# A hybrid trunk step: loads, waits, first expert choice and the start of the rows' turns rearranged in the opening

## The diff under test

- The first chunk is loaded as two halves with a semaphore each. Loads of constants, LayerNorm rows, x tiles 1 and 2 and the table of rows, which stood behind the prefetched chunks (the table: on the ScalarE queue at the start), are issued one small group after each further chunk.
- The first `v` product waits for x quarter by quarter and for the two halves of its chunk.
- ScalarE runs one Sqrt on a constant ahead of its first work.
- In `out`, each transpose for the channel mixer stands after the first half of the next column chunk; the first two query blocks do six of their eight products (`q head`) around the last transpose.
- The first head's experts 1 to 7 are taken from the sums of the eight best keys of each side, in routing part 1 (before: from the 16x16 sums, in part 7).
- The cut moves from the scores of keys 8 to 11 to those of 4 to 7: `q` 8 to 11 and their scores go into the items' turns.
- In the planner a late `exp` or `recip` no longer needs credit.

```diff
+            if n == 0 and h == 0 and c:
+                quarter("ffn", c - 1, ("add", 0, c - 1, 0))
...
-        for q in range(4) if n == 0 else ():
-            if q == c - 1 or q == c == 3:
-                quarter("ffn", q, ("add", 0, q, 0))
+        if n == 0 and c == 3:
+            out.append(("PE", ("q head", 0), 1.4, [("xT read", 0, "ffn", 0, 2)]))
+            quarter("ffn", 3, ("add", 0, 3, 0))
+            out.append(("PE", ("q head", 1), 1.4, [("xT read", 0, "ffn", 0, 2)]))
...
-    cut = [k for _, k, _, _ in first].index(("s read", 0, 0, 8, 4)) + 1
+    cut = [k for _, k, _, _ in first].index(("s read", 0, 0, 4, 4)) + 1
...
-                if mine and mine[-1][0][1][0] in ("exp", "recip") and p > due(mine[-1][0][1]) + 3:
+                late = bool(mine) and mine[-1][0][1][0] in ("exp", "recip") and p > due(mine[-1][0][1]) + 3
+                if late:
                     mine = mine[::-1]
...
-                if not mine or credit[e] <= 0.1 and not hurry and not tied:
+                if not mine or credit[e] <= 0.1 and not (hurry or tied or late):
                     break
...
-            for n in range(PREFETCHED):
+            for half in range(2):
+                ks = slice(4 * half, 4 * half + 4)
+                sp.dma_start(place_of(0)[0][:, ks, :], w_chunks[0][:, ks, :]
+                             ).then_inc((first_half_landed, place_of(0)[1])[half], 16)
+            for n in range(1, PREFETCHED):
                 load_chunk(n)
-            for row in range(2):
-                sp.dma_start(ln_full[:, row, :], (ln_gain, ln_bias)[row].partition_broadcast(P)).then_inc(ln_landed, 16)
...
+            def small(i):
+
+                if i < 2:
+                    sp.dma_start(ln_full[:, i, :], (ln_gain, ln_bias)[i].partition_broadcast(P)).then_inc(ln_landed, 16)
+                elif i < 6:
...
+                        sp.dma_start(dst, src).then_inc(const_landed, 16)
+                elif i == 6:
...
+                elif i < 9:
+                    for b in range(4 * (i - 7), 4 * (i - 6)):
+                        sp.dma_start(ws2[SS * b:SS * b + SS, :, :], w_s[0:SS, :, 0:SS]).then_inc(ws2_landed, 16)
+                elif i == 9:
...
+                elif i == 10:
+                    sp.dma_start(table, rows).then_inc(rows_landed, 16)
 
             for n in range(PREFETCHED, PASS_CHUNK0[2]):
                 load_chunk(n)
+                small(n - PREFETCHED)
...
                     for kk in range(KD):
+                        if (c, t) == (0, 0) and kk % 2 == 0:
+
+                            scalar_has_read(("xT", 0, "mix", 0, kk // 2))
+                            if kk == 0:
+                                pe.wait_ge(first_half_landed, 16)
+                            elif kk == 4:
+                                chunk(n, c)
...
-                    blocks(n, "q", b, xT, WIDTH[n])
+                    blocks(n, "q", b, xT, WIDTH[n], range(6, KD) if n == 0 and b < 2 else range(KD))
+                elif kind == "q head":
+
+                    if k[1] == 0:
+                        scalar_has_read(("xT", 0, "ffn", 0, 2))
+                    blocks(0, "q", k[1], xT, WIDTH[0], range(6))
...
-            act.dma_start(table, rows).then_inc(rows_landed, 16)
+
+            act.wait_ge(step, 2)
+            nc.scalar.activation(warm[:, :], eps[0:1, 0:1], ACT.Sqrt)
...
+                        V.tensor_copy(tif[:, 0:2, 0:8], ti[:, 0:2, 0:8])
+                        grid = pick[:, 0:4, :].rearrange("p a b -> p (a b)")
+                        V.tensor_tensor(grid.rearrange("p (a b) -> p a b", b=8),
+                                        tv[:, 0, 0:8].unsqueeze(2).to_broadcast([P, 8, 8]),
+                                        tv[:, 1:2, 0:8].to_broadcast([P, 8, 8]), ALU.add)
...
+                        V.max(cv[:, 0, 0:8], grid)
...
+                        V.max_index(ci[:, 0, 0:8], cv[:, 0, 0:8], grid)
...
+                        experts(0, 8, 8).then_inc(hastened, 1)
...
                     places(both, 0)
-                    if hasty:
-                        experts(0, 8).then_inc(hastened, 1)
```

More of the change, by code:

```diff
@@ L580, in trunk @@
         half_landed, gains_landed, ffn_gain_landed = sem("half_landed"), sem("gains_landed"), sem("ffn_gain_landed")
+        first_half_landed = sem("first_half_landed")
         rstd_ready, first_normed = sem("rstd_ready"), sem("first_normed")
@@ L664, in _ @@
             sp.dma_start(x[0][:, 512:D], x_tok[0:P, 512:D]).then_inc(x_landed[0], 16)
-            for n in range(PREFETCHED):
-                load_chunk(n)
-            for row in range(2):
-                sp.dma_start(ln_full[:, row, :], (ln_gain, ln_bias)[row].partition_broadcast(P)).then_inc(ln_landed, 16)
[L669 to L681, removed]
+            for half in range(2):
+                ks = slice(4 * half, 4 * half + 4)
+                sp.dma_start(place_of(0)[0][:, ks, :], w_chunks[0][:, ks, :]
+                             ).then_inc((first_half_landed, place_of(0)[1])[half], 16)
@@ new lines, in _ @@
+            for n in range(1, PREFETCHED):
+                load_chunk(n)
+            def small(i):
+                if i < 2:
+                    sp.dma_start(ln_full[:, i, :], (ln_gain, ln_bias)[i].partition_broadcast(P)).then_inc(ln_landed, 16)
+                elif i < 6:
+                    for dst, src in (
+                        (tril[:, :], tril_c), (smask[:, :, :], smask_c), (wsm[:, :, :], w_s),
+                        (bias[:, :], b_s), (iota[:, :], iota_c), (fold[:, :], fold_c),
+                        (convw[:, :, :], conv_w), (state[:, :, :, :], conv_state),
+                    )[2 * i - 4:2 * i - 2]:
+                        sp.dma_start(dst, src).then_inc(const_landed, 16)
+                elif i == 6:
+                    sp.dma_start(all_biases, b_s[0:GROUPS, :].rearrange("a b -> (a b)").partition_broadcast(P)
+                                 ).then_inc(bias_landed, 16)
+                elif i < 9:
+                    for b in range(4 * (i - 7), 4 * (i - 6)):
+                        sp.dma_start(ws2[SS * b:SS * b + SS, :, :], w_s[0:SS, :, 0:SS]).then_inc(ws2_landed, 16)
+                elif i == 9:
+                    sp.dma_start(ffn_gain, rows[GAIN_ROW["ffn", 0]].partition_broadcast(P)).then_inc(ffn_gain_landed, 16)
+                    for t in (1, 2):
+                        sp.dma_start(x[t][0:ROWS[t], :], x_tok[COL[t]:COL[t] + ROWS[t], :]).then_inc(x_landed[t], 16)
+                elif i == 10:
+                    sp.dma_start(table, rows).then_inc(rows_landed, 16)
@@ L768, in weigh, with blocks @@
                 mm.then_inc(v_tensor, 1)
-            def blocks(n, name, b, act, cols):
+            def blocks(n, name, b, act, cols, ks=range(KD)):
                 w = chunk(n, {"u": 8, "bch": 0, "q": 24 if n < 2 else 16}[name] + b // 2)
                 key, j = (name, n, b), b % 2
-                open_group(key)
-                for k in range(KD):
+                if 0 in ks:
+                    open_group(key)
+                for k in ks:
                     mm = nc.tensor.matmul(bank(key, WIDTH[n]), w[:, k, j * P:(j + 1) * P], act[:, k, 0:cols],
                                           start=(k == 0), stop=(k == KD - 1))
-                mm.then_inc(group_done, 1)
+                if KD - 1 in ks:
+                    mm.then_inc(group_done, 1)
             def quarter_sums(key, at, act, w, start, stop):
@@ L813, in do @@
                     n = 0 if t == 0 else 1
-                    w = chunk(n, c)
-                    if c == 0:
-                        scalar_has_read(("xT", 0, "mix", t, 1 if t else 3))
+                    w = chunk(n, c) if n or c else place_of(0)[0]
+                    if c == 0 and t == 1:
+                        scalar_has_read(("xT", 0, "mix", t, 1))
                     open_group(k)
                     for kk in range(KD):
+                        if (c, t) == (0, 0) and kk % 2 == 0:
[4 more added lines that the diff above has]
+                                chunk(n, c)
                         mm = nc.tensor.matmul(bank(k, WCOLS, ROWS[t]), (xT if t else raw_T)[:, kk, 0:ROWS[t]],
@@ L1202, in places, with experts @@
                     return dve.drain()
-                def experts(lo, hi):
+                def experts(lo, hi, w):
                     n = hi - lo
-                    V.tensor_single_scalar(cpos[:, 0:1, 0, lo:hi], ci[:, 0:1, lo:hi], 4, ALU.logical_shift_right)
-                    V.tensor_single_scalar(cpos[:, 0:1, 1, lo:hi], ci[:, 0:1, lo:hi], TOPK - 1, ALU.bitwise_and)
+                    V.tensor_single_scalar(cpos[:, 0:1, 0, lo:hi], ci[:, 0:1, lo:hi], w.bit_length() - 1,
+                                           ALU.logical_shift_right)
+                    V.tensor_single_scalar(cpos[:, 0:1, 1, lo:hi], ci[:, 0:1, lo:hi], w - 1, ALU.bitwise_and)
                     dve.drain()
@@ L1211, in experts @@
                     dve.drain()
```

(22 more changed lines are left out.)

## What the kernel has to compute

```python
def peer_block(xb):                               # 8 heads, 128 keys per side
    q = (xb @ w_query).reshape(T, HEADS, 2, 128)
    s = einsum('thpd,hpkd->thpk', q, sub_keys)
    sv, si = top_k(s, 16)                         # 16 best keys of each side
    cand = sv[:, :, 0, :, None] + sv[:, :, 1, None, :]
    cv, ci = top_k(cand.reshape(T, HEADS, 256), 16)
    idx = take(si[:, :, 0], ci // 16) * 128 + take(si[:, :, 1], ci % 16)
    g = softmax(cv)
    a = gelu(einsum('thkd,td->thk', expert_u[idx], xb))
    return einsum('thk,thkd->td', g * a, expert_v[idx])

for i in range(2):
    x = x + mixer_i(rms_norm(x, norm_mix[i]))
    x = x + peer(rms_norm(x, norm_ffn[i]))
y = rms_norm(x, norm_final)
```

## Baseline

| what | value |
|---|---|
| time, median of 3 runs | 1756.32 us (1755.81 to 1758.99) |
| profiled execution, its own time | 1755.09 us |
| span of the profiled execution | 1753.3 us |
| busy: TensorE, VectorE, ScalarE, GpSimd | 76%, 62%, 38%, 36% |
| mean granted TensorE clock | 0.811 |
| bytes moved by DMA | 719.43 MB, mean 410 GB/s |
| of it the indirect gathers | 604.02 MB |

### Profiler output for the unedited kernel

One profiled execution on the slowest core, in us unless ns is written; L12 is line 12 of the kernel. 1 busy time (PEld: TensorE's weight loads), 2 busy tenths in 40 slices (PEclk: granted clock), 3 DMA queues, 4 the chain that ended last, 5 costly groups with the idle time before them and its releaser, 6 DMA issues.

```text
span 1753.3 us, 23627 instructions
## 1 busy us (share of the span) xinstructions
PE 1323.9 (76%) x8378; PEld 638.9 (36%) x8378; DVE 1082.8 (62%) x2636; ACT 659.9 (38%) x2139; POOL 626.8 (36%) x580
## 2 busy tenths in 40 slices
PE   8999998998868777886654688687896666766634
PEld 6995554654535433441110255244441111111100
DVE  1358578555755566556677756677567766666454
ACT  2125444234434223343443533336343433433343
POOL 0014333333333223333343443343344444434442
PEclk9999998998989978987655699898886766666755
DMA  9979999999999999999999999999999999999997
GB/s 346 412 328 403 410 421 421 421 421 421 408 422 421 421 420 421 421 419 421 422 411 421 395 421 421 421 420 414 421 397 419 421 421 421 421 421 416 422 410 301
DMA packets 101478, 719.43 MB, mean 410 GB/s; under 512 B 12272, under 2 KB 13040, under 8 KB 14416
## 3 DMA queue, kind: packets, MB, share of 16 engines
q0 software_dynamic: 82944, 604.02, 83.3%
q1 hardware_dynamic: 17616, 113.17, 15.8%
q10 hardware_dynamic: 800, 0.74, 0.1%
HBM read 716.36 MB, written 1.52 MB: 409 GB/s over the span
## 4 chain that ended last, share of the span: by engine, by line
DMA 52%; PE 28%; DVE 6%; ACT 6%; issue 3%; SPq 2%; POOL 1%; DVEq 0%; ACTq 0%; POOLq 0%
DMA uvring<-expert_uv_dram,idx 51%; PE psum L764 11%; PE psum L775 8%; DVE uvring L1485 5%; PE psum L931 4%; ACT diag L1102 1%; PE psum L819 1%; ACT wgt L1098 1%; POOL uvring L717 1%; DMA wring<-w_chunks_dram 1%; SPq L674 1%; ACT a_gelu L1090 1%; ACT L1090 1%; PE psum L952 1%; PE psum L783 1%
## 5 line engine op out<-in xcount | busy, mean ns | idle before, releaser
L1485 DVE SCALAR_TENSOR_TENSOR uvring<-uvring,xn 128x1024 f32<-128x1024 f32 x576 | 705.1, 1225 | 547.0 <-DMA uvring<-expert_uv_dram,idx 534.4
L717 POOL DMA_INDIRECT uvring<-expert_uv_dram,idx x576 | 626.6, 1088 | 1105.1 <-PE psum L764 845.8
L764 PE MATMUL psum<-uvring,diag 64*64 64x512 f32 x4096 | 685.0, 762 | 305.6 <-ACT diag L1102 281.6
L1090 ACT ACTIVATE a_gelu<-a_raw 128x1 f32<-128x1 f32 x576 | 116.6, 202 | 880.0 <-DVE uvring L1485 861.9
L764 PEld LDWEIGHTS psum<-uvring,diag 64*64 64x64 f32 x4096 | 131.8, 155 | 733.5 <-ACT diag L1102 630.8
L775 PEld LDWEIGHTS psum<-xT,wring 128*128 128x128 f32 x1408 | 188.3, 195 | 66.4 <-issue 59.8
L775 PE MATMUL psum<-xT,wring 128*128 128x160 f32 (+1 forms) x1408 | 206.4, 301 | 3.1 <-DMA wring<-w_chunks_dram 3.1
L1102 ACT ACTIVATE diag<-twin,wgt 128x64 f32<-128x64 f32 x512 | 178.1, 348 | 48.9 <-PE psum L764 1.5
L1098 ACT ACTIVATE wgt<-a_gelu,gate 128x1 f32<-128x1 f32 x576 | 169.7, 295 | 20.9
L756 PE MATMUL psum<-uvring,diag 128*32 128x256 f32 x512 | 67.2, 630 | 95.3 <-ACT diag L1102 83.7
L775 PEld LDWEIGHTS psum<-xT,kept 128*128 128x128 f32 x576 | 75.6, 197 | 24.2 <-issue 24.2
(11 more groups left out here) (162 smaller groups left out, 862.8 us busy)
## 6 DMA issues: line engine op xcount, KB each, us to landing
wring<-w_chunks_dram SPq DMA_DIRECT2D x67, 1024.0 KB
uvring<-w_chunks_dram SPq DMA_DIRECT2D x20, 1024.0 KB, 12.3
kept<-w_chunks_dram SPq DMA_DIRECT2D x12, 1024.0 KB, 14.4
uvring<-expert_uv_dram,idx POOLq DMA_INDIRECT x576
uvring<-ln_gain_dram SPq DMA_DIRECT2D x1, 1024.0 KB, 26.3
uvring<-ln_bias_dram SPq DMA_DIRECT2D x1, 1024.0 KB, 27.8
keys<-sub_keys_dram SPq DMA_DIRECT2D x2, 512.0 KB, 17.2
arena<-w_chunks_dram SPq DMA_DIRECT2D x1, 1024.0 KB, 18.0
```

What stands on the lines that cost most here:

```text
L717: pool.indirect_dma_start(uvring[:, n % RING, :], None, expert_uv, bass.IndirectOffsetOnAxis(ap=idx[t][:, i:i + 1], axis=0),).then_inc(uv_ ...
L764: mm = nc.tensor.matmul(acc[64 * j:64 * j + 64, 512 * i:512 * (i + 1)], diag[64 * i:64 * i + 64, n % DIAGS, :], row[64 * i:64 * i + 64, D ...
L1090: nc.scalar.activation(a_gelu[:, c:c + 1], a_raw[:, c:c + 1], ACT.Gelu_apprx_tanh).then_inc(gelu_done, 1)
L1485: nc.vector.scalar_tensor_tensor(out=uvring[:, slot, 0:D], in0=uvring[:, slot, 0:D], scalar=1.0, in1=xn[t][:, :], op0=ALU.mult, op1=ALU.mu ...
```

## On the chip

Run time stayed within half a per cent, up by 0.32%.

The changed kernel takes 1761.95 us (median of 9 runs, 1759.91 to 1763.68) against 1756.71 us of the kernel before beside it (9 runs, 1754.94 to 1758.99): a ratio of 1.0032, 95% interval 1.0024 to 1.0040. It is slower by 5.2 us. The profiled execution took 1761.95 us, with a span of 1760.2 us against 1753.3.

What follows compares the result with a forecast made beforehand. Past the opening the transfers were taken to set the pace (418 GB/s from 180 to 1740 us), so gains come from their standing time, mostly in the opening: 3 + 2.5 + 1 = 6.5 us, giving 1749.8 us, between 1743 and 1756.

Steps and rivals of the forecast that it cites:

- 3 + 2.5 + 1 = 6.5 us: Whole kernel: 3 us from TensorE's earlier start, 2.5 us from chunk 9's wait, 1 us from 140 to 150 us.
- land late before the spatial mixing: Opening: small loads might land late ahead of the spatial mixing; allowed for only in the range, with no size given.
- Each microsecond by which TensorE's first pass shortens should come out of that gap and stay won: Opening: a shorter first pass of TensorE cuts the transfers' gap, DMA share 0.17 from 90 to 100 us, one for one.
- Start of the first product: TensorE's start at 10.63 us: half chunks, waits by quarters of x, moved row table and early root table win 3 us.
- The wait for chunk 9: TensorE's 2.50 us wait at 47.40 goes once chunk 9 is issued ahead of the small loads: 2.5 us.
- Query heads: They fill the hole ahead of 106.01, about 1 us; not counted because transfers have restarted by then.
- Second gather some 3 us earlier: The second gather waits 4.94 us for its experts; the 8x8 sums should bring it some 3 us earlier.
- First row buffers free about 7 us sooner: Behind the first gathers, TensorE frees the first row buffers about 7 us sooner, where transfers are nearly full.
- The stretch around 140 us: From 140 to 150 us transfers run at 374 GB/s, 1.1 us below the pace of 418: 1 us to win.
- the strongest way to a slower kernel: Query blocks among the rows' turns and late small loads make TensorE outlast transfers, losing some 10 us: 1760 us; slower 0.10.

## Looking back

### Why the prediction was wrong

Forecast was 1749.8 us between 1743 and 1756; measured were 1761.95 us, on the other side of the kernel before.

**The main cause.** The eight loads of 0.5 KB into `ws2` came too late. They were moved from ahead of chunk 9 to behind chunks 16 and 17. In the changed kernel the last of them was issued at 51.61 us and landed 10.31 us later, behind the chunk of 1 MB issued at 48.24. VectorE needs them to mask the spatial weights and waited 14.17 us; TensorE, which had come to the spatial products 5.4 us sooner than before, waited 8.17 us. Its granted clock was 0.50 from 64 to 69 us, the lower of its two levels (1.2 GHz), after that idle time. The spatial mixing, from its first product to the start of `out`, took 17.13 us instead of the 14.29 of the kernel before: another 2.8 us. Together 11.0 us; with nothing but those eight loads issued earlier, right behind the prefetched chunks, the changed kernel fell by 10.1 us to 1751.86 us.

The Trainium skill's page "DMA: Bandwidth & Descriptors", section "Queues, rings and completion order", says that on each DMA engine descriptors are consumed in ring order; this trace fits that, with 10.31 us for 0.5 KB behind queued chunks, though no run here shows the order by itself. The Trainium skill's page "TensorE: Matmul & The Clock Gate", section "What's actually happening", gives 1.2 GHz as the level of an idle engine; this trace agrees with 0.50 behind the wait of 8.17 us.

**The step that failed.** The sum of the gains was "3 + 2.5 + 1 = 6.5 us": an earlier first product, no wait for chunk 9, and fuller transfers behind the first gathers. It took the small loads out of the way of chunk 9 and gave their new places no price; measured, those of `ws2` cost the 8.17 us wait and the 2.8 us of slow products behind it. That they might "land late before the spatial mixing" was said, but only as room in the range. No deadline was worked out, though the trace of before had what it takes: the spatial products would start near 61.80 - 5.5 = 56.3 us, and the loads stood behind chunks 16 and 17, which wait for `u` to use chunks 8 and 9. An estimate from the rows of before: the use of chunk 9 ends near 51.1 us (47.40 and a third of 10.98), or 45.6 after the change, and the last of the small constants landed 11.9 us after its issue:

```profile
state<-conv_state_dram SPq DMA_DIRECT2D x1, 64.0 KB, 11.9
```

That gives 57.5 us for a load behind chunk 17, past the 56.3 at which TensorE comes, before any time for issuing the eight.

**What the other steps were worth.**
- "Each microsecond by which TensorE's first pass shortens should come out of that gap and stay won": nearly so. With the `ws2` loads earlier the first scores came 11.80 us sooner than in the changed kernel (102.58 against 114.38) and the time fell by 10.1. With the old cut back as well (the queries and scores of keys 8 to 11 ahead of the first item again), they came 7.2 us sooner than in the kernel before (103.04 against 110.26), and the time was 8.0 us below it: more than the 6.5 forecast, once the late loads and the moved cut are gone.
- Start of the first product, 3 us: the second `v` product began at 13.99 instead of 16.77 us, 2.8.
- The wait for chunk 9, 2.5 us: gone, as forecast.
- Query heads, about 1 us and not counted: from the end of `out` to the first scores 4.37 us instead of 6.10.
- Second gather some 3 us earlier: it came 3.15 us behind the first instead of 6.01, 2.9.
- First row buffers free about 7 us sooner: counted from the first gather, the eighth came after 15.36 us instead of 24.04, 8.7 sooner.
- The stretch around 140 us, 1 us: undersized. It was read from one window of 10 us, and the whole stretch lay below the pace. From 120 to 200 us the transfers went from 405 to 421 GB/s, 3.0 us. Most of that came with the moved cut: with the `ws2` loads earlier and the old cut back they went to 410, 1.0 us.
- Missing from the sum: that the query blocks, once in the rows' turns, push the second pass's queries later, to a stretch in which TensorE was busy for all of 20 us (500 to 520) and the transfers fell to 320 GB/s. From 460 to 560 us they fell from 416 to 400 GB/s, 3.8 us. With the `ws2` loads earlier and the old cut back the kernel took 1748.24 us, 3.6 less than with the new cut.

As the strongest way to a slower kernel the prediction named late small loads and moved query blocks, which would make TensorE outlast the transfers for several turns: 1760 us. Its time was near by luck: both its causes were at work, but the larger one acted before the first turn and by letting TensorE wait, not by loading it.

What stays open: how much each of the rest (the halves, the waits by quarters, the early Sqrt, the query heads, the 8x8 sums, the planner's rule for a late `exp`) is worth alone was not measured. Nor is it shown why the moved small loads alone, in the kernel before, cost 2.7 us in the median and some 6 us in the profiled execution, or by what the later queries of the second pass make the transfers fall.

### What to carry to other kernels

A load's size did not tell its price on a shared queue here (0.5 KB landed after 10.31 us): what counted was when its first reader wanted it, and what stood ahead of it. When small loads are put between large ones, write down for each the time at which its reader comes, after all other savings of the change, and order them by that; a change that brings the reader forward tightens every deadline at once. Where transfers set the pace, add up GB/s times length by stretch before and after: here the sum gave 6.4 to 6.8 of the 6.9 us, by the width of the windows, and showed that two stretches lose, not one. For the moved cut it gave only 1.4 of 2.8 us, so a run that undoes the step has to confirm it.

### What the runs showed of the hardware

- The issue of a 0.5 KB load on the SyncE queue took 0.61 us at best, but eight of them took 6.59 us in the kernel before, 10.58 us (4.50 and 6.08) in the changed one, and 16.88 us when they stood right behind the nine prefetched chunks; the longest single one took 6.06 us. There they held the load of chunk 9 back to 24.99 us (14.19 in the changed kernel), without harm: its reader came later.
- Four spatial products took 1.23 us and the sixteen products behind them 3.62 us after TensorE's wait of 8.17 us, at a granted clock of 0.50; without the wait, at 1.00, they took 0.61 and 1.95.
